# GpSimd masks of a chunked RWKV-7 scan without their waits on VectorE, and one TensorE wait for all masks in place of two

## The diff under test

GpSimd's masks of level 4 and of Aak no longer wait for v_parts. The three attention matrices are masked in the order Arb, Aak, Ark instead of Aak, Arb, Ark. TensorE waits for all three masked matrices ahead of the products of Aak with v, where it waited for the first one, and the wait for all three ahead of the products with Y is gone. No data and no other instruction changes.

```diff
                     for part in range(2):
-                        if lv == 4:
-                            pool.wait_ge(sem("v_parts"), 2 * t + part + 1)
                         hs = slice(HEADS // 2 * part, HEADS // 2 * (part + 1))
                         ins = pool.tensor_tensor(r_level[lv][:, t, hs, :], r_M[:, t, hs, :], mask, ALU.mult)
                     ins.then_inc(sem("level_masked"), 1)
...
             of_level(4)
-            for name in ("Aak", "Arb", "Ark"):
+            for name in ("Arb", "Aak", "Ark"):
                 dst, mask, copied = MASKED[name]
                 pool.wait_ge(sem("mat_copied"), copied)
                 pool.wait_ge(sem("mat_done"), 12)
                 all_heads = dst.rearrange("p t h s -> p (t h) s")
                 for part in range(4):
-                    if name == "Aak":
-                        pool.wait_ge(sem("v_parts"), 4 + part + 1)
                     some = all_heads[:, HEADS // 2 * part:HEADS // 2 * (part + 1), :]
...
                     if lv == 4:
-                        pe.wait_ge(sem("mat_masked"), 1)
+                        pe.wait_ge(sem("mat_masked"), 3)
                         pe.wait_ge(sem("v_parts"), 8)
...
                         pe.wait_ge(sem("invY"), 18 + 2 * t)
                         pe.wait_ge(sem("turned"), 24)
-                        pe.wait_ge(sem("mat_masked"), 3)
```

## The program it belongs to

```python
def _wkv7_scan(r, w, k, v, kk, kka):
    bsz, _, nh, n = r.shape
    xs = tuple(jnp.moveaxis(t, 1, 0) for t in (r, w, k, v, kk, kka))

    def step(S, inp):
        r_t, w_t, k_t, v_t, kk_t, kka_t = inp
        sa = jnp.einsum('bhvk,bhk->bhv', S, -kk_t)
        S = (S * w_t[:, :, None, :] + sa[..., None] * kka_t[:, :, None, :]
             + v_t[..., None] * k_t[:, :, None, :])
        y = jnp.einsum('bhvk,bhk->bhv', S, r_t)
        return S, y
    S0 = jnp.zeros((bsz, nh, n, n), jnp.float32)
    _, y = lax.scan(step, S0, xs)
    return jnp.moveaxis(y, 0, 1)
...
    y = (y + bonus.reshape(bsz, seq, d)) * g.astype(f32)
```

## Baseline

| what | value |
|---|---|
| time, median of 3 runs | 1096.39 us (1094.7 to 1096.71) |
| time of the profiled execution | 1096.71 us |
| its span | 1094.9 us |
| granted TensorE clock, mean | 0.981 |
| TensorE matmul busy | 1031.2 us (94%) |
| VectorE busy | 474.8 us (43%) |
| ScalarE busy | 469.9 us (43%) |
| GpSimd busy | 405.7 us (37%) |

### Its profile

How to read it: one execution, slowest core, us unless ns; L and a number is a source line. 1 busy time by engine, 2 the same in 40 slices (tenths; PEclk the granted TensorE clock), 3 DMA queues, 4 the chain that set the end, 5 groups by cost and what they waited for, 6 DMA issues and landing times.

```text
span 1094.9 us, 21044 instructions
## 1 busy us (share of the span) xinstructions
PE 1031.2 (94%) x9117; PEld 858.6 (78%) x9130; DVE 474.8 (43%) x718; ACT 469.9 (43%) x682; POOL 405.7 (37%) x322
## 2 busy tenths in 40 slices
PE   8999999999999999999999999999899989977766
PEld 6899889988998998789879999998888855533332
DVE  4042431111115579653477777876633452111103
ACT  6445344455457675444154444443745321210112
POOL 1889877889985232652200000000575100000000
PEclk9999999999999999999999999999999999988889
DMA  9855556555553553000269987978645979999996
GB/s 346 289 166 189 192 175 183 197 165 185 191 192 112 160 177 113 4 3 4 80 235 314 346 309 291 326 269 269 217 168 208 418 293 422 420 421 419 421 420 230
DMA packets 104866, 261.15 MB, mean 239 GB/s; under 512 B 6432, under 2 KB 61088, under 8 KB 91472
## 3 DMA queue, kind: packets, MB, share of 16 engines
q1 hardware_dynamic: 99424, 249.78, 62.1%
q10 hardware_dynamic: 5360, 10.17, 2.8%
HBM read 258.88 MB, written 1.05 MB: 237 GB/s over the span
## 4 chain that ended last, share of the span: by engine, by line
PE 78%; DMA 9%; DVE 5%; ACT 2%; SPq 2%; issue 2%; POOL 1%; ACTq 0%; DVEq 0%; POOLq 0%
PE ps L2056 19%; PE ps L2057 18%; PE ps L2058 18%; DMA ring<-in_w_expert_down 6%; DMA ring<-in_w_expert_gate 2%; PE ps L2842 2%; PE ps L2911 2%; PE ps L2469 2%; PE ps L2481 2%; PE ps L2815 2%; SPq L586 1%; POOL wlo L612 1%; PE ps L2829 1%; PE ps L2277 1%; PE ps L2853 1%
## 5 line engine op out<-in xcount | busy, mean ns | idle before, releaser
L612 POOL TENSOR_TENSOR wlo<-raw,whi 128x512 fp32r<-128x512 f32 x288 | 368.1, 1321 | 406.1 <-DVE diag L1185 243.2
L2056 PE MATMUL ps<-Hh,whi 128*128 128x256 f32 x832 | 237.2, 285 | 1.6 <-DVE Hl L1715 1.6
L2057 PE MATMUL ps<-Hl,whi 128*128 128x256 f32 x832 | 235.4, 283 | 0.0
L2058 PE MATMUL ps<-Hh,wlo 128*128 128x256 f32 x832 | 235.4, 283 | 0.0
L682 ACT ACTIVATE whi<-raw 128x2048 fp32r<-128x2048 f32 x114 | 215.4, 1909 | 25.7 <-PE ps L2058 20.5
L2056 PEld LDWEIGHTS ps<-Hh,whi 128*128 128x128 f32 x832 | 159.6, 192 | 1.5 <-issue 1.0
L2057 PEld LDWEIGHTS ps<-Hl,whi 128*128 128x128 f32 x832 | 159.6, 192 | 0.9 <-issue 0.2
L2058 PEld LDWEIGHTS ps<-Hh,wlo 128*128 128x128 f32 x832 | 159.6, 192 | 0.0
L2056 PE MATMUL ps<-whi,Fh 128*128 128x512 f32 x256 | 100.2, 391 | 0.0
L2057 PE MATMUL ps<-wlo,Fh 128*128 128x512 f32 x256 | 99.8, 390 | 0.0
L2058 PE MATMUL ps<-whi,Fl 128*128 128x512 f32 x256 | 99.7, 389 | 0.0
(11 more groups left out here) (417 smaller groups left out, 1756.2 us busy)
## 6 DMA issues: line engine op xcount, KB each, us to landing
raw<-in_ffn_w SPq DMA_DIRECT2D x64, 1024.0 KB, 5.3
arena<-in_w_ada SPq DMA_DIRECT2D x24, 1024.0 KB, 7.2
ring<-in_w_expert_up SPq DMA_DIRECT2D x19, 1024.0 KB, 26.3
ring<-in_w_expert_gate SPq DMA_DIRECT2D x18, 1024.0 KB, 22.1
ring<-in_w_expert_down SPq DMA_DIRECT2D x17, 1024.0 KB, 25.4
raw<-in_sgu_w_in SPq DMA_DIRECT2D x16, 1024.0 KB, 8.2
raw<-in_rwkv_w_rkv SPq DMA_DIRECT2D x12, 1024.0 KB, 5.1
arena<-in_w_expert_up SPq DMA_DIRECT2D x11, 1024.0 KB, 25.7
```

The source lines that it names most:

```text
L612: ins = pool.tensor_tensor(wlo[n % RING][:, at], raw[n % RING][:, at], whi[n % RING][:, at].bitcast(F32), ALU.subtract)
L2056: pe.matmul(o, sh, mh, start=start, stop=False, skip_group_check=True)
L2057: pe.matmul(o, sh, ml, start=False, stop=False, skip_group_check=True)
L2058: return pe.matmul(o, sl, mh, start=False, stop=stop, skip_group_check=True)
```

## Forecast, written ahead of the run

TensorE was taken to set the pace through its triangular-inverse products, with GpSimd off the path. The sum on the path was 0.0 us, so 1096.3 us was forecast, range 1094.4 to 1098.0 us.

## Timing with the edit

The edit cost 1.1% of the run time.

The changed kernel takes 1108.01 us (median of 4 runs, 1107.34 to 1109.26) against 1096.41 us before (median of 4 runs as well): 11.6 us more, a ratio of 1.011 with an interval of 1.0093 to 1.0128. Slower, where no change was forecast. Its profiled execution took 1108.46 us with a span of 1106.7 us, 11.8 us above the span before.

The account below looks back on a forecast made before the run.

Parts of the forecast that it names:

- GpSimd's own times: GpSimd's masks without waits: 16 masks of 1.27 us left from 461.94 us, 20.3 us, ending at about 482.3 us.
- TensorE's new wait: Ahead of the Aak products at 497.61 us: all three masked matrices ready with 15.3 us of slack, costing nothing.
- the masks' early end brings nothing forward: GpSimd after the masks: its next work comes long after, so ending them 15 us sooner gains nothing.
- the step on the side effect: VectorE beside masks, 462 to 482 us: bonus product 0.90 us instead of 0.65 us, slips expected to stay hidden.
- the worst case: Eight level 2 and 3 blocks each 0.25 us later add 2.0 us; with longer additions some 3 us, 1099.4 us.
- The longest of the level masks, 1.747 us: GpSimd's masks: even if all took this long, they would end at 489.9 us, still 7.7 us early.
- the slack of VectorE: VectorE's additions into the inverse: blocks come every 1.87 us and TensorE has other products meanwhile, so slips stay hidden.

## Afterwards

### Why the prediction was wrong

**The cause.** The change is slower by 11.6 us because VectorE's first bonus product (v times the bonus factors, done beside level 2 of the inverse), which reads two operands from SBUF, is kept out by GpSimd's unbroken stream of masks: it takes 12.29 us where it took 0.65 us. VectorE's next addition into the inverse stands behind it, TensorE stands still for 10.2 us waiting for it, and then works at half clock for about 6 us. With the bonus product's second operand read from PSUM, and the same stream beside it, the product took 0.65 us and the kernel 1096.79 us. With only GpSimd's eight waits taken out of the kernel before, and nothing else changed, it took 1107.94 us. Either half of these waits taken out alone cost nothing (1096.41 us without those of the level-4 masks, 1096.32 us without those of the Aak masks, in the changed kernel), as in neither kernel does VectorE meet a stream of masks that has run long without a break.

**Right: GpSimd's own times, and TensorE's new wait.** The prediction had 16 masks left from 461.94 us and their end at about 482.3 us; they ended at 481.40 us, each mask starting 1.23 us after the one before it, and TensorE's products of Aak with v began at 510.23 us. That the new order and the moved wait cost nothing was right too: without them, but with GpSimd's waits gone, the loss was the same.

**Right: the masks' early end brings nothing forward.** GpSimd's next work started at 530.96 us against 518.33 us before, later by as much as TensorE was.

**Wrong: the step on the side effect.** The prediction said that masks beside VectorE cost it 0.25 us a block (0.65 us alone, 0.90 us with a mask running), that this stays hidden, and that the worst case is some 3 us. The 0.25 us was read as a fixed small slowdown; it is a wait. In the trace before, the bonus product of 0.90 us began at 475.26 us and ended at 476.16 us, and the mask beside it ran from 474.34 to 475.62 us: the product ended 0.54 us after the mask. The product at 471.68 us took 0.68 us and ended at 472.36 us, 0.55 us after a mask that ended at 471.81 us. The lines of the timeline before:

```profile
449.12 2.99 POOL L642 TENSOR_TENSOR wkv<-arena,cst 128x512 f32<-128x512 f32 x2 [1.78 <-DVE arena L1511]
449.89 1.07 DVE L1521 TENSOR_TENSOR arena<-arena,cst 128x512 f32<-128x512 f32 x1
...
471.68 0.68 DVE L1561 TENSOR_TENSOR wkv<-arena,small 128x512 f32<-128x512 f32 x1
...
474.34 1.28 POOL L642 TENSOR_TENSOR wkv<-arena,cst 128x512 f32<-128x512 f32 x1 [0.63 <-DVE wkv L1561]
```

The longest of the level masks, 1.747 us, was taken as a bound on how slow a mask can be. It looks like the same wait from the other side: it began at 450.36 us, beside a VectorE product of 449.89 to 450.96 us that reads two SBUF operands, and took about 0.5 us longer than the others. In the kernel with the level-4 waits put back, twelve masks with four such VectorE instructions among them took 16.58 us in place of 14.71 us, again about 0.5 us for each.

Read so, the price is not fixed at 0.25 us; it is what VectorE has to wait for, and that can be the rest of one mask or the rest of the whole stream. Beside the bonus products before, it was at most one mask of 1.27 us, because each mask waited for a VectorE instruction and the next could not stand behind it. The waits that the change took out were what bounded it.

The Trainium skill has such a pair (SBUF — State Buffer, "Who interferes with whom"): a tensor_tensor with both inputs in SBUF contends with GpSimd's reads, and a VectorE instruction with at most one SBUF input, outside the 2-port modes, does not. The trace agrees: the product stood still, and the reduction with one SBUF input took its 0.64 us beside the stream. The Trainium skill (SBUF — State Buffer, "Summary: rules for kernel authors") also has the second of the two to issue blocked until the first finishes, which here would be at most one mask, 1.3 us. The measurement decides: the product waited some 11.7 us of its 12.29 us, with nine further masks started in it, about nine times as long.

**Wrong: the slack of VectorE.** That TensorE has other products to do meanwhile holds for about 1.2 us, since it asks for VectorE's second addition of a level when it comes to the fourth block of that level (before, that addition ended at 471.01 us and TensorE came to the fourth block at about 472.3 us). VectorE's mean subtraction of 1.64 us was hidden (1096.32 us with the level-4 waits alone put back); a product of 12.29 us could not be.

**Missing: the clock.** TensorE was busy 1.25 of the 11 us from 471 to 482 us; from 482 to 488 us its granted clock was 0.50, the level of 1.2 GHz. There, 32 products took 1.92 us in place of 0.93 us, the 16 transposes behind them with their waits for ScalarE 3.70 us in place of 2.42 us (473.34 to 475.76 us before), and the next 64 products 2.32 us in place of 1.99 us. The sum of the shift is 10.2 of standstill + 1.0 + 1.3 + 0.3 = 12.8 us, against 12.6 us measured at the Aak products. The prediction had no term for the clock, some 2.6 us of that sum. The Trainium skill (TensorE: Matmul & The Clock Gate, "What's actually happening") has an idle array at 1.2 GHz; the trace agrees, at 0.50.

**When a stream shuts VectorE out.** Not every one does. With three masks run since GpSimd last stood waiting for another engine, VectorE waited only for the running mask: its first subtraction of the mean from v (beside level 3) took 1.64 us with the level-4 waits put back, the bonus product 1.52 us with one wait on TensorE ahead of level 4. With 16 masks run since the last break, it waited for the whole stream: 12.29 us. With a wait for completion between any two masks there was no long stall at all, whatever the count. So a gap between GpSimd's instructions lets VectorE in, and so does a stream that is young. Where the line lies between 3 and 16 masks is open, and so is what it should be counted from. In the kernel with the one wait on TensorE, VectorE asked at 482.17 us, eleven masks after the break, and waited only for the running mask (1.73 us), but it had got in five times since the break. In the changed kernel it had last got in at 450.8 us, beside the second mask of the stream, and 14 masks ran between that and its next request. Why age matters is open too; a queue of GpSimd's that fills up and from then on asks again without a gap would fit, but was not shown.

### What to carry to other kernels

A semaphore wait that no data needs may still be paying for itself: before it is taken out, look at what will then overlap. Beside a long run of GpSimd instructions, VectorE instructions with two SBUF operands are the ones to check: if one ends a fixed time after the end of a GpSimd instruction (here 0.55 us, for an instruction of 0.65 us), it is waiting and not slowed, and the price can be all that is left of the run. Either break the run or let VectorE read one operand from PSUM (1096.79 us). One wait was break enough (1096.71 us), but it was one at which GpSimd stood for 3.89 us, shortly before VectorE asked. A wait that is already met is no break: the changed kernel still has two ahead of each attention matrix, and its masks ran through them without a gap. Keeping such VectorE instructions from standing ahead of what TensorE waits for should help as well, but was not tried here.

### What the runs showed of the hardware that was not expected

- A VectorE instruction of 0.65 us was held off for 11.6 us across ten GpSimd instructions, nine of which began after it asked. In streams broken three masks earlier such instructions were held off for 0.9 and 1.0 us.
- The wait for GpSimd's masks is inside the VectorE instruction's duration in the timeline, not in the idle time before it: VectorE counts as busy for all 12.29 us.
- The half clock can last. In the profiled execution of the kernel with only GpSimd's waits taken out, 1116.69 us against a median of 1107.94 us, the granted clock stayed at 0.50 until 506 us at least, though TensorE was busy all the time from 487 to 506 us; in the changed kernel it was back near 1.00 there. The busy time by stretch of that kernel:

```profile
482.00:487.00 5.00, 4.73 (x45) 4.33 (x46) 4.65 (x9) 1.19 (x2) 0.00 (x0) 0.50 0.01 3
487.00:500.00 13.00, 13.00 (x233) 12.67 (x233) 3.42 (x6) 2.73 (x6) 0.00 (x0) 0.50 0.01 3
500.00:503.00 3.00, 3.00 (x35) 2.73 (x34) 2.90 (x6) 0.00 (x0) 0.00 (x0) 0.50 0.00 0
503.00:506.00 3.00, 3.00 (x8) 2.36 (x7) 0.48 (x1) 1.16 (x2) 0.00 (x0) 0.50 0.00 0
```
